# Fetched tokens' h rows kept in PSUM, and the two gate parts summed by TensorE in 128-column products

## The diff under test

`h_rows` no longer lies in SBUF. TensorE turns h of the fetched tokens into the two PSUM banks of `gbank[0]` where the dots begin (ahead of `u` tile 27, not after tile 3), and VectorE reads it there for each dot; ScalarE's copy to SBUF is gone. The gate quads, which had four banks, get the other two (`gate_sums`), one for each of two quads. Per token there were one matmul of 256 columns, high and low part side by side; now there are two matmuls of 128 columns with the same `hot` as the stationary operand, the second of which is added to the first in PSUM. ScalarE copies the finished sum to `stage`, and VectorE's addition (`gates_out`) is gone; what waited for it waits for ScalarE's copy.

```diff
@@ -355,7 +355,6 @@
     hot = sb("hot", [P, 2, 2, QUAD, NKEYS], F32R)
     gate_hi = hot[:, 0, 0].rearrange("p t e -> p (t e)")[:, 0:DENSE_T]
     place[0] = max(place[0], ranked_end)
-    h_rows = sb("h_rows", [P, D])
     row_of = sb("row_of", [P, PICKS], U32)
     share = sb("share", [P, PICKS])
     z = sb("z", [P, PICKS])
@@ -393,6 +392,9 @@
 
     keys_at = bank[2][:, 0:NKEYS]
     high_part = bank[2][:, NKEYS:]
+
+    h_rows = gbank[0][:].rearrange("p t n e -> p (t n e)")
+    gate_sums = [misc[2 + i].rearrange("p (t e) -> p t e", t=QUAD) for i in range(2)]
 
     posf = gbank[1][:].rearrange("p (n t) m e -> p n (t m e)", n=2)
 
@@ -887,10 +889,6 @@
 
             for n in range(4):
                 u_tile(n)
-            act.wait_ge(S("h_rows"), past["h_rows"] + 1)
-            for n in range(2):
-                last = act.activation(h_rows[:, n * SEQ:(n + 1) * SEQ], misc[2 + n][:], ACT.Copy)
-            last.then_inc(S("h_copied"), 1)
 
             first = 16
             with act.Fori(0, (first - 4) // 4) as i:
@@ -926,13 +924,13 @@
                 act.wait_ge(S("g_mm"), past["g_mm"] + q + 1)
                 if b >= 2 and o == 0:
                     act.wait_ge(S(f"stored{b % 2}"), past[f"stored{b % 2}"] + 16 * PIECES * (b // 2))
-                act.activation(stage[:, b % 2, :, o:o + QUAD], gbank[q % 2][:, :, 0].rearrange("p t e -> p e t"),
+                act.activation(stage[:, b % 2, :, o:o + QUAD], gate_sums[q % 2].rearrange("p t e -> p e t"),
                                ACT.Copy).then_inc(S("g_hi"), 1)
 
             def store_piece(b, i):
 
                 own = slice(i * NKEYS // PIECES, (i + 1) * NKEYS // PIECES)
-                act.wait_ge(S("g_out"), past["g_out"] + BATCH_QUADS * (b + 1))
+                act.wait_ge(S("g_hi"), past["g_hi"] + BATCH_QUADS * (b + 1))
                 act.dma_start(g_dram[layer][b][:, own].rearrange("p e t -> p (e t)"),
                               stage[:, b % 2, own, :].rearrange("p e t -> p (e t)")).then_inc(S(f"stored{b % 2}"), 16)
 
@@ -1133,7 +1131,7 @@
             pe.wait_ge(S("acted"), past["acted"] + v + 1)
             if v == 0:
                 pe.wait_ge(emptied_sem["a"], emptied("a", t - 1))
-                pe.wait_ge(S("g_out"), past["g_out"] + QUADS)
+                pe.wait_ge(S("g_hi"), past["g_hi"] + QUADS)
             hi, lo = w_hi[:, t % RING, :], w_lo[:, t % RING, :]
             for c in range(DENSE_C):
                 own = slice(c * P, (c + 1) * P)
@@ -1149,6 +1147,7 @@
         def turn_sums(layer):
 
             past = counted(layer)
+            pe.wait_ge(S("dotted"), past["dotted"] + PICKS)
             pe.wait_ge(S("added"), past["added"] + PICKS)
             pe.wait_ge(S("y_rows"), past["y_rows"] + 2 * DENSE_C)
             for k in range(DC):
@@ -1462,8 +1461,9 @@
 
             def turn_h():
 
+                pe.wait_ge(S("exT"), past["exT"] + 2)
                 for k in range(DC):
-                    out = gbank[1][:].rearrange("p t n e -> p (t n) e")[:, k, :]
+                    out = h_rows[:, k * P:(k + 1) * P]
                     for n, h in enumerate((h_hi, h_lo)):
                         last = pe.matmul(out, h[:, k, DENSE_T:].bitcast(F32), ident[:], start=(n == 0),
                                          stop=(n == 1))
@@ -1471,7 +1471,6 @@
 
             for n in range(4):
                 u_tile(t0 + n)
-            turn_h()
             with pe.Fori(0, (U_EARLY - 4) // 4) as i:
                 for n in range(4, 8):
                     u_tile(t0 + n, off=i * 4)
@@ -1490,10 +1489,13 @@
                 pe.wait_ge(S("one"), past["one"] + q + 1)
                 pe.wait_ge(S("one_lo"), past["one_lo"] + q + 1)
                 if q >= 2:
-                    pe.wait_ge(S("g_out"), past["g_out"] + q - 1)
+                    pe.wait_ge(S("g_hi"), past["g_hi"] + q - 1)
+                if q < 2:
+                    pe.wait_ge(S("gate_lo"), past["gate_lo"] + 1)
                 for u in range(QUAD):
-                    last = pe.matmul(gbank[q % 2][:, u].rearrange("p n e -> p (n e)"), hot[:, q % 2, 0, u, :],
-                                     plane[:, q % 2, u].rearrange("p n e -> p (n e)"), start=True, stop=True)
+                    for n in range(2):
+                        last = pe.matmul(gate_sums[q % 2][:, u, :], hot[:, q % 2, 0, u, :], plane[:, q % 2, u, n, :],
+                                         start=(n == 0), stop=(n == 1))
                 last.then_inc(S("g_mm"), 1)
 
             quad_at = {quad_step(q): q for q in range(QUADS)}
@@ -1507,6 +1509,8 @@
                 return before
 
             for n in range(U_EARLY, NKEYS):
+                if n == ROWS_FROM:
+                    turn_h()
                 u_tile(t0 + n, ready=gate_quads(n))
             for v in range(NKEYS):
                 v_tile(layer, v)
@@ -2038,7 +2042,6 @@
             dve.tensor_tensor(ex[:, 2, :, :, :], topv[:], topv[:, :, :, 0:1].to_broadcast([P, CH, PH, TOPK]),
                               ALU.subtract).then_inc(S("gate_arg"), 1)
             at_pair = topi[:].rearrange("p c h k -> p (c h k)")
-            dve.wait_ge(S("h_copied"), past["h_copied"] + 1)
             ranks = [P, CH * PH, TOPK]
             dve.memset(fifteen[:], TOPK - 1)
             dve.tensor_copy(posf[:, 0], at_pair)
@@ -2100,21 +2103,15 @@
                                   high_part[:, tok].unsqueeze(2).to_broadcast(wide), ALU.mult
                                   ).then_inc(S("one"), 1)
 
-            def gates_out(q):
-
-                b, o = q // BATCH_QUADS, QUAD * (q % BATCH_QUADS)
-                sums = stage[:, b % 2, :, o:o + QUAD]
-                dve.wait_ge(S("g_hi"), past["g_hi"] + q + 1)
-                dve.tensor_tensor(sums, sums, gbank[q % 2][:, :, 1].rearrange("p t e -> p e t"), ALU.add
-                                  ).then_inc(S("g_out"), 1)
-
             one_hots(0)
             one_hots(1)
             def dot(j):
 
                 row = u_rows[:, j % U_ROWS, :]
                 dve.wait_ge(S(f"u_row{layer}_{j % U_ROWS}"), 16 * (j // U_ROWS + 1))
-                dve.tensor_tensor_reduce(row, row, h_rows[:], 1.0, 0.0, ALU.mult, ALU.add, z[:, j:j + 1]
+                if j == 0:
+                    dve.wait_ge(S("h_rows"), past["h_rows"] + 1)
+                dve.tensor_tensor_reduce(row, row, h_rows, 1.0, 0.0, ALU.mult, ALU.add, z[:, j:j + 1]
                                          ).then_inc(S("dotted"), 1)
 
             def add_row(j):
@@ -2143,7 +2140,7 @@
                     dve.wait_ge(emptied_sem["a"], emptied("a", DENSE[layer] + NKEYS - KEPT + n))
                     x = gel[:, n % 4, :]
                 if n == 0:
-                    dve.wait_ge(S("g_out"), past["g_out"] + QUADS)
+                    dve.wait_ge(S("g_hi"), past["g_hi"] + QUADS)
                 loaded = x[:, 0:REST].rearrange("p (b t) -> p b t", b=STORED)
                 dve.tensor_tensor(loaded, loaded, gates[:, u % 2, :, j, :], ALU.mult)
                 dve.tensor_tensor(x[:, REST:], x[:, REST:], stage[:, STORED % 2, (n - KEPT) % NKEYS, :],
@@ -2166,7 +2163,6 @@
                 while q < QUADS and quad_step(q) < (n + 1) * DC:
                     if q + 2 < QUADS:
                         one_hots(q + 2)
-                    gates_out(q)
                     q += 1
                 for j in rows_of(n):
                     dot(j)
```

More of the change, by code:

```diff
@@ L130 @@
 COUNTS = {"scores": N_WQ, "sc": N_WQ, "ranked": N_WQ, "gate_arg": 1, "gate_exp": 1, "ex": 3, "ex_tp": 3,
-          "exT": 5, "hot": QUADS, "one": QUADS, "one_lo": QUADS, "gate_lo": 1, "g_mm": QUADS, "g_hi": QUADS, "g_out": QUADS, "stored0": 16 * PIECES * ((STORED + 1) // 2), "stored1": 16 * PIECES * (STORED // 2), "picked": 2,
-          "h_rows": 1, "h_copied": 1, "v_row": 16 * PICKS // V_ROWS, "dotted": PICKS, "z_gel": 2,
+          "exT": 5, "hot": QUADS, "one": QUADS, "one_lo": QUADS, "gate_lo": 1, "g_mm": QUADS, "g_hi": QUADS, "stored0": 16 * PIECES * ((STORED + 1) // 2), "stored1": 16 * PIECES * (STORED // 2), "picked": 2,
+          "h_rows": 1, "v_row": 16 * PICKS // V_ROWS, "dotted": PICKS, "z_gel": 2,
           "added": PICKS, "acc": DENSE_C - 1, "y_rows": 2 * DENSE_C, "turned": DC,
```

## What the kernel has to compute

```python
def peer_ffn(h, w_query, sub_keys1, sub_keys2, expert_u, expert_v):
    ...
    expert = e1 * PEER_NKEYS + e2
    gate = jax.nn.softmax(top_v.astype(jnp.float32), axis=-1).astype(h.dtype)
    ...
    def block(args):
        xt, et, gt = args
        act = jax.nn.gelu(jnp.einsum("td,thkd->thk", xt, expert_u[et]), approximate=False) * gt
        return jnp.einsum("thk,thkd->td", act, expert_v[et])
```

## The kernel as it stood

| what | before |
|---|---|
| median of three runs | 3112.63 us |
| profiled execution, span | 3113.5 us |
| PE busy (matmuls) | 3056.8 us, 98% |
| DVE busy | 2702.0 us, 87% |
| ACT busy | 1520.0 us, 49% |
| POOL busy | 1666.1 us, 54% |
| share of PE in the chain that ended last | 78% |
| share of DVE in it | 12% |

### Profiler output for the unedited kernel

How to read it: one execution, slowest core, us unless ns; L and a number is a source line. 1 busy time by engine, 2 the same in 40 slices (tenths; PEclk the granted TensorE clock), 3 DMA queues, 4 the chain that set the end, 5 groups by cost and what they waited for, 6 DMA issues and landing times.

```text
span 3113.5 us, 45098 instructions
## 1 busy us (share of the span) xinstructions
PE 3056.8 (98%) x15712; PEld 2712.4 (87%) x15712; DVE 2702.0 (87%) x4904; ACT 1520.0 (49%) x2732; POOL 1666.1 (54%) x925
## 2 busy tenths in 40 slices
PE   7999999999999999999999999999999999999999
PEld 6888899999999888888777668999999998888887
DVE  7987997999998898998686659998999998988887
ACT  4344335666665333333445743346667663333332
POOL 3433356998896465442343113457988986532221
PEclk9999999999999999999898999999999999999999
DMA  6623246899899999999233022357999999999996
GB/s 255 243 102 122 82 152 214 315 341 358 314 353 374 384 382 384 380 392 371 95 103 115 1 96 95 101 176 249 367 339 332 348 343 373 378 378 369 349 350 235
DMA packets 312924, 833.57 MB, mean 268 GB/s; under 512 B 26672, under 2 KB 147520, under 8 KB 312720
## 3 DMA queue, kind: packets, MB, share of 16 engines
q1 hardware_dynamic: 182272, 425.25, 38.8%
q0 software_dynamic: 74000, 268.81, 23.5%
q10 hardware_dynamic: 56448, 136.86, 11.6%
HBM read 735.91 MB, written 94.90 MB: 267 GB/s over the span
## 4 chain that ended last, share of the span: by engine, by line
PE 78%; DVE 12%; DMA 4%; POOL 2%; issue 2%; ACT 1%; ACTq 0%; SPq 0%; DVEq 0%
PE banks L1143 18%; PE gbank L1143 9%; PE banks L1123 9%; PE banks L1124 9%; PE banks L1125 9%; PE banks L1103 4%; PE banks L1105 4%; PE banks L1104 4%; DMA raw<-stream_dram 3%; DVE u_rows L2117 2%; PE gbank L1495 2%; POOL w_lo L557 1%; DVE hot L2094 1%; DVE ada_w L1618 1%; POOL u_rows L574 1%
## 5 line engine op out<-in xcount | busy, mean ns | idle before, releaser
L557 POOL TENSOR_TENSOR w_lo<-raw,w_hi 128x1024 fp32r<-128x1024 f32 x351 | 867.0, 2472 | 611.7 <-ACT w_hi L639 607.8
L639 ACT ACTIVATE w_hi<-raw 128x1024 fp32r<-128x1024 f32 x613 | 646.8, 1055 | 602.1 <-PE banks L1143 331.3
L582 POOL DMA_INDIRECT v_rows<-v_dram,row_of x256 | 388.4, 1517 | 589.6 <-DVE fetched L2132 574.3
L1123 PE MATMUL banks<-h_hi,w_hi 128*128 128x384 f32 x2048 | 686.5, 335 | 2.2 <-POOL w_lo L557 2.2
L1124 PE MATMUL banks<-h_lo,w_hi 128*128 128x384 f32 x2048 | 684.8, 334 | 0.0
L1125 PE MATMUL banks<-h_hi,w_lo 128*128 128x384 f32 x2048 | 684.7, 334 | 0.0
L2117 DVE CUSTOM_DVE_ANT_0 u_rows<-u_rows,h_rows 128x1024 f32<-128x1024 f32 x256 | 451.7, 1771 | 9.0 <-DMA u_rows<-u_dram,row_of 8.9
L574 POOL DMA_INDIRECT u_rows<-u_dram,row_of x256 | 369.9, 1445 | 123.0 <-DVE z L2117 82.9
L1123 PEld LDWEIGHTS banks<-h_hi,w_hi 128*128 128x128 f32 x2048 | 384.9, 188 | 3.4 <-POOL w_lo L557 3.4
L1124 PEld LDWEIGHTS banks<-h_lo,w_hi 128*128 128x128 f32 x2048 | 384.6, 188 | 0.0
L1125 PEld LDWEIGHTS banks<-h_hi,w_lo 128*128 128x128 f32 x2048 | 384.5, 188 | 0.0
(11 more groups left out here) (385 smaller groups left out, 5116.1 us busy)
## 6 DMA issues: line engine op xcount, KB each, us to landing
raw<-stream_dram SPq DMA_DIRECT2D x613, 512.0 KB, 6.2
gel_dram<-gel ACTq DMA_DIRECT2D x248, 192.0 KB, 4.8
gin<-gel_dram SPq DMA_DIRECT2D x62, 768.0 KB, 10.7
g_dram<-stage ACTq DMA_DIRECT2D x56, 768.0 KB, 10.1
gates<-g_dram SPq DMA_DIRECT2D x64, 672.0 KB, 7.4
ada_w<-ada_dram ACTq DMA_DIRECT2D x34, 512.0 KB, 6.6
ada_out<-ada_dram ACTq DMA_DIRECT2D x18, 512.0 KB, 4.6
ada_first<-ada_dram SPq DMA_DIRECT2D x8, 1024.0 KB, 17.6
```

The source lines that it names most:

```text
L557: pool.tensor_tensor(w_lo[:, s, :], raw[:, s, :], w_hi[:, s, :].bitcast(F32), ALU.subtract).then_inc(split_lo, 1)
L582: pool.indirect_dma_start(v_rows[:, j % V_ROWS, :], None, (v0, v1)[layer], bass.IndirectOffsetOnAxis(ap=row_of[:, j:j + 1], axis=0)).then_ ...
L639: act.activation(w_hi[:, s, :], raw[:, s, :], ACT.Copy).then_inc(split_hi, 1)
L1123: pe.matmul(out, wh, h_hi[:, k, 0:DENSE_T], start=(k == 0), stop=False)
```

## Forecast, written ahead of the run

TensorE was taken to bound the u tiles with gate quads (busy 464.94 of 466.70 us). 192 quads at 0.41 us more make 79 us, and 3112.6 + 79 is 3191 us; predicted 3190 us, range 3166 to 3206 us.

## Timing with the edit

Slower: a run takes 2.2% more time than it did.

The kernel became slower: 3185.03 us (3180.17 to 3197.06, four runs) against 3118.02 us (3101.39 to 3127.61, four runs), a ratio of 1.0223 with a 95% interval of 1.0191 to 1.0255, or some 67 us at the medians. The profiled execution has a span of 3185.4 us against 3113.5 us, 71.9 us more.

What follows compares the result with a forecast made beforehand.

Steps and rivals of the forecast that it cites:

- The price of a quad: Gate quads among u tiles: eight matmuls paced by weight loads, 0.11 us each, 0.88 us instead of 0.47 us.
- The sum: Both layers' gate stretches: 0.41 us more for each of 192 quads, 79 us, giving 3191 us from 3112.6.
- What was to bring nothing: Gate stretches: VectorE's removed addition, 0.68 us a quad, 131 us in both layers, and ScalarE's short copy lie off the path.
- Turning h: On TensorE, for the fetched tokens: costs what it cost before, only later; no size given.
- The step that missed: Dots on VectorE: reading PSUM costs about the same as before, and VectorE now has room.
- The other side: Gate quads: second product finds its stationary operand in place, quad stays 0.47 us, about 3108 us; within 1% had chance 0.09.

## Review

### Why the prediction was right

**The main cause.** TensorE bounds the stretch of `u` tiles in which the gates are made (busy 464.94 of 466.70 us), and the change gives it twice as many matmuls there for the same sums. Putting the two 128-column products in place of one of 256 columns, with all else as before, took 3189.16 us, 1.0249 (1.0201 to 1.0298) of the kernel before, while the whole change took 1.0223 (1.0191 to 1.0255). Keeping the rows of h in PSUM alone took 3108.82 us, a ratio of 0.9984 (0.9957 to 1.0011).

**The price of a quad.** A quad is the gate products of four tokens. The forecast was eight matmuls of 0.11 us, each paced by its own weight load, 0.88 us instead of 0.47 us. The trace shows 0.90 us instead of 0.48 us, and the gate stretches (the `u` tiles with quads among them, one in each layer) grew by 39.4 and 38.0 us. The mechanism was tested from four sides. Halving the moving columns of each product left a quad at 0.90 us. Halving the number of products made it 0.45 us. Halving the stationary columns, with eight products of 128 moving columns, made it 0.53 us, with loads shown at 136 instead of 191 ns. And spreading the products among long matmuls kept the stretch at 507.1 us, where I had expected 462 to 470 us: by the starts of the loads just one runs ahead. So in these streams a matmul costs the longer of two times: that of its own columns, and that of the weight load that follows it. At 256 columns (0.12 us) the load was covered; at 128 it is not. The Trainium skill's page "TensorE: Matmul & The Clock Gate", section "LDWEIGHTS (loading the stationary operand)", has a load take the number of stationary columns over 1.2 in ns, which makes an estimate of 107 ns for 128 and 53 ns for 64; the 0.10 to 0.11 us from load to load here, the loads shown 55 ns shorter with 64 columns, and the quad that fell from 0.90 to 0.53 us agree.

**The sum.** 192 quads of 0.41 us made 79 us. The two stretches gave 77.4 us in the profiles, and the medians of the products changed alone 77.6 us. The medians of the whole change are 67 us apart, and the interval of the ratio, 60 to 80 us, holds the sum at its upper end. What is left lies, as far as the profiles show, in how long the granted clock is low outside the gate stretches: in the profiles of this case the stretch between the first layer's `v` tiles and the second layer's first quad takes 593.1 us at a mean clock of 0.97 and 618.4 us at 0.93, with the same code. Single times go with the clock as well: the kernel before took 3094.12 us at a mean of 0.994 and 3126.6 us at 0.986, and at like means (0.986 and 0.991) the whole change is 70 to 78 us slower. That the forecast of 3190 us came as near as 5 us to 3185.03 us is in part luck: the median of before had itself moved from 3112.63 to 3118.02 us. Why the clock is lower in one execution than in another is open.

**What was to bring nothing.** The forecast was that VectorE's addition, 131 us in both layers, lies off the path. Its place was taken by waiting: VectorE's idle time ahead of the one-hots, the operands that it makes for the quads, grew from 30.7 to 363.2 us. Turning h was to cost TensorE what it did before, only later, and took 3.49 us at either place in the first layer (409.88 to 413.37 us before, 506.83 to 510.32 us after). The product change alone left VectorE 71.6 us busier in the first stretch than the whole change did, and the stretch is 506.10 us long in both.

**The step that missed.** Dots that read PSUM were to cost VectorE about the same. They fell from 1771 to 1213 ns at the mean, 143 us in all (451.7 to 308.3 us); with the products changed and the rows left in SBUF they stayed at 1770 ns. As VectorE isn't the bound here, the time didn't show it.

**The other side.** The strongest way to no loss was that the second product of a token finds its stationary operand in place. Eight weight loads stand in the trace for eight matmuls, and one product a token, which repeats no weights, took half as long: the repeated load costs what any load costs. A form that leaves the second load out was not tried.

### What to carry to other kernels

Count matmuls, not only columns: in a stream in which every matmul brings its own 128 stationary columns, one with 128 moving columns costs nearly as much as one with 256 (0.11 and 0.12 us here), so cutting a product in two to save another engine's addition nearly doubles its price when TensorE is the bound. Putting short products among long ones doesn't hide their loads; wider moving operands or narrower stationary ones do help. And before work is moved between engines, look at which one is busy without gaps in that stretch: here VectorE gave up a quarter of its work in the gate stretch and only waited more.

### What the runs showed of the hardware

A dot with both tensors in SBUF waits for GpSimd. Two stretches of the timeline of the kernel before, first GpSimd, then VectorE:

```profile
522.64 2.41 POOL L557 TENSOR_TENSOR w_lo<-raw,w_hi 128x1024 fp32r<-128x1024 f32 x1
...
523.77 2.38 DVE L2117 CUSTOM_DVE_ANT_0 u_rows<-u_rows,h_rows 128x1024 f32<-128x1024 f32 x1
526.08 0.08 DVE L2117 DVE_READ_ACCUMULATOR2_ANT z<- 128x1 f32 x1
```

And after the change:

```profile
705.45 2.42 POOL L559 TENSOR_TENSOR w_lo<-raw,w_hi 128x1024 fp32r<-128x1024 f32 x1 [1.56 <-ACT w_hi L641]
...
705.98 1.21 DVE L2114 CUSTOM_DVE_ANT_0 u_rows<-u_rows,gbank 128x1024 f32<-128x1024 f32 x1
707.12 0.08 DVE L2114 DVE_READ_ACCUMULATOR2_ANT z<- 128x1 f32 x1
```

Before, the dot started at 523.77 us and GpSimd's subtraction ended at 525.05 us; the dot ended some 1.1 us after that, as if it had begun only then. After, a dot beside the same subtraction took 1.21 us. Over all 256 dots the range was 1205 to 4089 ns with h in SBUF and is 1206 to 1222 ns with h in PSUM. GpSimd gains as well: issuing a fetch of `u` rows took 1445 ns at the mean before, 991 ns after, 980 ns with the rows of h in PSUM alone, and 1211 ns with the products changed alone, where the rows are in SBUF. The Trainium skill's page "SBUF — State Buffer", section "SBUF: two separate sides", has VectorE and GpSimd share a pair of ports under an exclusive lock, which a VectorE operation takes when it has two SBUF inputs (against a GpSimd operation that reads SBUF), and which blocks the other for the whole instruction. The traces agree: the dot with two SBUF inputs ended 1.1 us after the subtraction, and the one with an input in PSUM ran beside it in 1.21 us. For a kernel that VectorE bounds beside a GpSimd as busy as here, one operand of such an operation in PSUM would be worth some 0.56 us each (1771 - 1213 ns), an estimate that no run here tests.

The other thing not expected is that only one set of weights seems to be loaded ahead. With the short products spread among the long ones, a load started at 702.55 us, and the next only at 702.74 us, when the matmul that uses the first had started (702.73 us), though loads can follow each other after 0.10 us. The eight spread products still cost 0.12 us each. That the waiting load was already in the queue is not seen in the trace.
